# One overflow body for the odd experts, and the squares of a norm summed on VectorE

**Profile.** The page is one execution under the profiler, slowest core; times in us unless marked ns, Lnnn a source line. Parts: engine busy times, 40 slices in busy tenths (PEclk is TensorE's granted clock), DMA queues, the critical chain, the costliest instruction groups (busy, mean ns, idle before and its releaser), DMA issues.

```text
span 1988.0 us, 26850 instructions
## 1 busy us (share of the span) xinstructions
PE 1758.3 (88%) x9475; PEld 1013.3 (51%) x9476; DVE 671.6 (34%) x1423; ACT 521.1 (26%) x1061; POOL 154.1 (8%) x190
## 2 busy tenths in 40 slices
PE   5999899989987998889998599999978999888884
PEld 3766565668754443334433487778933333222222
DVE  3465355445544111011111665673441111111103
ACT  4354444442321111001110454552321111011011
POOL 0053021000000000000000225320000000000000
PEclk9999999999998999999999699999989999999997
DMA  8346565323327999999999443334398999999993
GB/s 319 133 169 208 195 228 179 134 65 96 111 116 281 419 421 421 421 421 421 421 421 420 151 133 94 109 96 134 126 388 332 422 419 420 421 421 421 420 421 132
DMA packets 96051, 550.59 MB, mean 277 GB/s; under 512 B 14162, under 2 KB 15650, under 8 KB 42724
## 3 DMA queue, kind: packets, MB, share of 16 engines
q1 hardware_dynamic: 83108, 526.89, 67.0%
q0 software_dynamic: 4224, 11.35, 2.1%
q10 hardware_dynamic: 8640, 11.28, 1.6%
HBM read 537.15 MB, written 12.32 MB: 276 GB/s over the span
## 4 chain that ended last, share of the span: by engine, by line
PE 62%; DMA 17%; DVE 7%; SPq 6%; ACT 4%; issue 3%; POOL 0%; ACTq 0%; POOLq 0%; DVEq 0%
DMA moe<-in_w_exp_gate_up_dram 15%; PE ps L782 13%; PE ps L495 8%; PE ps L497 8%; PE ps L496 8%; PE ps L798 7%; SPq L414 4%; PE ps L768 3%; PE ps L717 2%; PE ps L644 2%; PE ps L673 2%; PE ps L655 2%; DMA moe<-in_w_mod_dram 1%; SPq L419 1%; PE ps L553 1%
## 5 line engine op out<-in xcount | busy, mean ns | idle before, releaser
L782 PE MATMUL ps<-moe,ht 128*64 128x512 f32 x2048 | 473.6, 600 | 65.6 <-DMA moe<-in_w_exp_gate_up_dram 59.8
L782 PEld LDWEIGHTS ps<-moe,ht 128*64 128x64 f32 x2048 | 137.1, 137 | 392.0 <-issue 270.6
L1640 DVE TENSOR_TENSOR arena<-arena,ps 128x256 f32<-128x256 f32 x64 | 26.9, 421 | 716.0 <-ACT arena L1197 716.0
L495 PE MATMUL ps<-ht_hi,w_hi 128*128 128x512 f32 (+1 forms) x704 | 252.5, 359 | 2.4 <-ACT arena L1086 1.6
L497 PE MATMUL ps<-ht_hi,w_lo 128*128 128x512 f32 (+1 forms) x704 | 243.9, 347 | 0.0
L496 PE MATMUL ps<-ht_lo,w_hi 128*128 128x512 f32 (+1 forms) x704 | 243.8, 346 | 0.0
L798 PE MATMUL ps<-moe,arena 128*64 128x512 f32 x1024 | 233.8, 598 | 1.3
L1297 DVE TENSOR_TENSOR w_lo<-ws,w_hi 128x1024 fp32r<-128x1024 f32 (+1 forms) x122 | 148.2, 1219 | 222.3 <-ACT w_hi L991 222.2
L991 ACT ACTIVATE w_hi<-ws 128x1024 fp32r<-128x1024 f32 (+1 forms) x122 | 125.3, 1027 | 180.1 <-PE ps L497 146.1
L495 PEld LDWEIGHTS ps<-ht_hi,w_hi 128*128 128x128 f32 x704 | 133.5, 190 | 25.1 <-issue 9.2
L497 PEld LDWEIGHTS ps<-ht_hi,w_lo 128*128 128x128 f32 x704 | 133.4, 189 | 16.8
(11 more groups left out here) (250 smaller groups left out, 2055.5 us busy)
## 6 DMA issues: line engine op xcount, KB each, us to landing
moe<-in_w_exp_gate_up_dram SPq DMA_DIRECT2D x256, 1024.0 KB, 23.5
moe<-in_w_exp_down_dram SPq DMA_DIRECT2D x128, 1024.0 KB, 25.1
ws<-in_w_in_dram SPq DMA_DIRECT2D x92, 512.0 KB, 4.2
moe<-in_w_mod_dram SPq DMA_DIRECT2D x29, 1536.0 KB, 6.3
y_rows<-arena ACTq DMA_DIRECT2D x164, 64.0 KB, 5.6
ws<-in_w_branch_dram SPq DMA_DIRECT2D x16, 512.0 KB, 3.5
ws<-in_w_out_dram SPq DMA_DIRECT2D x16, 512.0 KB, 3.6
arena<-in_w_mod_dram SPq DMA_DIRECT2D x3, 1536.0 KB, 20.2
```

Source lines behind the costliest of these rows:

```text
L495: pe.matmul(ps[:, bank, 0:cols], w[:, k, :], a_hi, start=(i == 0), stop=False)
L782: mm = pe.matmul(ps[BLK * j:BLK * j + BLK, 2, :].rearrange("p (g n) -> p g n", g=2), xg[:, k, BLK * s:BLK * s + BLK], w[k // 2][:, k % 2, ...
```

**Old kernel.**

- median of 3 runs: 1990.43 us (1987.48 to 1993.87)
- the profiled execution: 1990.19 us, span 1988.0 us
- TensorE matmul (PE) busy: 1758.3 us, 88%
- VectorE (DVE) busy: 671.6 us, 34%
- ScalarE (ACT) busy: 521.1 us, 26%
- chain that ended last: PE 62%, DMA 17%, DVE 7%, SyncE's queue 6%, ACT 4%, issue 3%
- mean granted TensorE clock: 0.971

**Reference program.**

```python
def rms_norm(x, g):
    y = xf * lax.rsqrt(jnp.mean(xf * xf, axis=-1, keepdims=True) + NORM_EPS)
    return (y * g).astype(x.dtype)
...
    x = x + mx[2] * merge_branches(ya, yb, yc, px['gates'], w_branch[l], w_out[l])
    hx = modulate(rms_norm(x, norm2_g[l]), mx[3], mx[4])
    ...
    def run_block(args):                     # one expert on the rows routed to it
        xb, e = args
        return (jax.nn.silu(xb @ w_gate[e]) * (xb @ w_up[e])) @ w_down[e]
```

**Modification.** The sums of squares: chunk 0 is squared straight into `rs`, VectorE adds the squares of chunks 1 to 7 to it (`add_square`), and TensorE makes one mean product of the sum. This holds for the first norm of layer 0 and the second norm of both layers. The expert loop of TensorE: each round of four experts becomes an inner loop of two halves; experts 0 and 2 each stand under an `If` on the half with an overflow body of their own, the overflow body of experts 1 and 3 stands once, and their main parts stand under an `If` each.

```diff
-            def mean(l, which, c):
+            def mean(l, which):
                 w = width(l) if which != "n1" else NTOK
-                if c == 0:
-                    claim(6)
-                pe.wait_ge(g["sq_done"].sem, g["sq_done"].at(l, which, c))
-                pe.matmul(pv_bank[:, 0:w], mean_w[:, :], sq[c % 3][:, 0:w], start=(c == 0), stop=(c == KC - 1)) \
-                    .then_inc(g["mean_done"].sem, g["mean_done"].tick(l, which, c))
+                claim(6)
+                pe.wait_ge(g["sq_added"].sem, g["sq_added"].at(l, which, KC - 1))
+                pe.matmul(pv_bank[:, 0:w], mean_w[:, :], rs[:, 0:w], start=True, stop=True) \
+                    .then_inc(g["mean_done"].sem, g["mean_done"].tick(l, which, KC - 1))
...
                     free[bank] = (g["added"], (l, n))
-                    if n:
-                        mean(l, "n2", n - 1)
-                mean(l, "n2", KC - 1)
+                mean(l, "n2")
...
+                def overflow(e, ready, places):
                     n = pe.value_load(n_of[0:1, bass.ds(e, 1)], min_val=0, max_val=NTOK)
                     pe.nop(nofuse=True)
                     with pe.If(n > BLK):
...
                 with pe.Fori(0, QUADS) as four:
-                    for s in range(FOUR):
-                        expert(FOUR * four + s, four, s)
+                    with pe.Fori(0, 2) as half:
+                        with pe.If(half < 1):
+                            places = pieces_of(l, 0, four)
+                            overflow(FOUR * four, ("xg_set", gathered + 4 * four + 4), places)
+                            expert(FOUR * four, four, 0, places)
+                        pe.nop(nofuse=True)
+                        with pe.If(half > 0):
+                            places = pieces_of(l, 2, four)
+                            overflow(FOUR * four + 2, ("xg_held", QUADS * FOUR * l + 4 * four + 2), places)
+                            expert(FOUR * four + 2, four, 2, places)
+                        pe.nop(nofuse=True)
+                        odd = pieces_of(l, 1, four, half)
+                        overflow(FOUR * four + 2 * half + 1, ("xg_held", QUADS * FOUR * l + 4 * four + 2 * half + 1), odd)
+                        with pe.If(half < 1):
+                            expert(FOUR * four + 1, four, 1, odd)
+                        pe.nop(nofuse=True)
+                        with pe.If(half > 0):
+                            expert(FOUR * four + 3, four, 3, odd)
+                        pe.nop(nofuse=True)
...
-                    if c >= 3:
-                        act.wait_ge(g["mean_done"].sem, g["mean_done"].at(l, which, c - 3))
-                    nc.scalar.activation(sq[c % 3][:, 0:w], xt[:, c, 0:w], ACT.Square) \
+                    if c >= 4:
+                        act.wait_ge(g["sq_added"].sem, g["sq_added"].at(l, which, c - 3))
+                    nc.scalar.activation((sq[c % 3] if c else rs)[:, 0:w], xt[:, c, 0:w], ACT.Square) \
...
+            def add_square(l, which, c):
+                w = width(l) if which != "n1" else NTOK
+                dve.wait_ge(g["sq_done"].sem, g["sq_done"].at(l, which, c))
+                if c > 1:
+                    dve.wait_ge(g["sq_added"].sem, g["sq_added"].at(l, which, c - 1))
+                v.tensor_tensor(rs[:, 0:w], rs[:, 0:w], sq[c % 3][:, 0:w], ALU.add) \
+                    .then_inc(g["sq_added"].sem, g["sq_added"].tick(l, which, c))
...
+            for c in range(1, KC):
+                add_square(0, "n1", c)
             reciprocal_rms(0, "n1")
...
                     leave_weights(l, ("wo", n))
+                    if n >= 2:
+                        add_square(l, "n2", n - 1)
+                add_square(l, "n2", KC - 1)
```

More of the change, by code:

```diff
@@ L263, in hybrid_block @@
             bias3 {" ".join(f"gu_in{i}{j}" for i in range(2) for j in range(4))} wd_in00 wd_in01 wd_in10 wd_in11 y_saved yo_saved yt_saved yg_got0 yg_got1 yg_got2 yg_got3 out_saved
-            in_turned in_copied prep vec_ready cond_silu cond_turned cond_cols vecs_turned vec_cols sq_done mean_done rstd_sqrt
+            in_turned in_copied prep vec_ready cond_silu cond_turned cond_cols vecs_turned vec_cols sq_done sq_added mean_done rstd_sqrt
             rstd_done norm_mul norm_add h_hi h_lo w_hi_set w_lo_set mt_hi_set mt_lo_set vt_done vt_copied
@@ L280, in hybrid_block, with pieces_of @@
         yg_got = [g[f"yg_got{i}"] for i in range(4)]
+        def pieces_of(l, s, four, half=0):
+            turn = PAIRS * l + 2 * four + s // 2 + half + 1
+            return [(wgu[s % 2][i], gu_in[s % 2][i], turn) for i in range(4)] + [(wd[s % 2][i], wd_in[s % 2][i], turn) for i in range(2)]
         def mod_place(i):
@@ L566, in modt @@
                 free[bank] = (g["mod_summed"], (l, n))
-            def mean(l, which, c):
+            def mean(l, which):
                 w = width(l) if which != "n1" else NTOK
-                if c == 0:
-                    claim(6)
-                pe.wait_ge(g["sq_done"].sem, g["sq_done"].at(l, which, c))
-                pe.matmul(pv_bank[:, 0:w], mean_w[:, :], sq[c % 3][:, 0:w], start=(c == 0), stop=(c == KC - 1)) \
-                    .then_inc(g["mean_done"].sem, g["mean_done"].tick(l, which, c))
-                if c == KC - 1:
-                    free[6] = (g["rstd_sqrt"], (l, which))
+                claim(6)
+                pe.wait_ge(g["sq_added"].sem, g["sq_added"].at(l, which, KC - 1))
+                pe.matmul(pv_bank[:, 0:w], mean_w[:, :], rs[:, 0:w], start=True, stop=True) \
+                    .then_inc(g["mean_done"].sem, g["mean_done"].tick(l, which, KC - 1))
+                free[6] = (g["rstd_sqrt"], (l, which))
             pe.wait_ge(g["mean_in"].sem, 16)
-            for c in range(KC):
-                mean(0, "n1", c)
+            mean(0, "n1")
             pe.wait_ge(g["cond_cols"].sem, g["cond_cols"].at(0))
@@ L771, in gather, with landed, gate_up @@
                         mm.then_inc(g["xg_done"].sem, 1)
-                def gate_up(s, slot, landed, turned):
-                    w = wgu[slot]
+                def landed(piece):
+                    pe.wait_ge(piece[1].sem, 16 * piece[2])
+                def gate_up(s, places, turned):
                     for k in range(KC):
                         if k % 2 == 0:
-                            pe.wait_ge(gu_in[slot][k // 2].sem, landed * 16)
+                            landed(places[k // 2])
                             if s == 0:
@@ L782, in gate_up @@
                             mm = pe.matmul(ps[BLK * j:BLK * j + BLK, 2, :].rearrange("p (g n) -> p g n", g=2), xg[:, k, BLK * s:BLK * s + BLK],
-                                           w[k // 2][:, k % 2, 512 * j:512 * j + 512].rearrange("p (g n) -> p g n", g=2), start=(k == 0), stop=(k == KC - 1))
+                                           places[k // 2][0][:, k % 2, 512 * j:512 * j + 512].rearrange("p (g n) -> p g n", g=2), start=(k == 0), stop=(k == KC - 1))
                             if k % 2 and j:
@@ L790, in turn_h, with down @@
                     mm.then_inc(g["hidt_done"].sem, 1)
-                def down(bank, src, s, landed):
-                    w = wd[s]
+                def down(bank, src, places):
                     for k in range(4):
                         if k % 2 == 0:
-                            pe.wait_ge(wd_in[s][k // 2].sem, landed * 16)
+                            landed(places[4 + k // 2])
                         for j in range(2):
                             mm = pe.matmul(ps[BLK * j:BLK * j + BLK, bank, :], src[:, k % 2, BLK * (k // 2):BLK * (k // 2) + BLK],
-                                           w[k // 2][:, k % 2, 512 * j:512 * j + 512], start=(k == 0), stop=(k == 3))
+                                           places[4 + k // 2][0][:, k % 2, 512 * j:512 * j + 512], start=(k == 0), stop=(k == 3))
                             if k % 2 and j:
@@ L803, in _, with more_slots @@
                 quarters = [slice(MORE * j, MORE * j + MORE) for j in range(4)]
-                def more_slots(more, slot, landed):
+                def more_slots(more, places):
                     pe.wait_ge(g["picko_set"].sem, more + 1)
@@ L822, in more_slots @@
                         if k % 2 == 0:
-                            pe.wait_ge(gu_in[slot][k // 2].sem, landed * 16)
+                            landed(places[k // 2])
                         at = MORE * k
                         for j in range(4):
-                            w = wgu[slot][k // 2][:, k % 2, 512 * (j // 2):512 * (j // 2) + 512].rearrange("p (g n) -> p g n", g=2)
+                            w = places[k // 2][0][:, k % 2, 512 * (j // 2):512 * (j // 2) + 512].rearrange("p (g n) -> p g n", g=2)
                             mm = pe.matmul(ps[quarters[j], 6, 0:256].rearrange("p (g n) -> p g n", g=2), xg_o[:, at:at + MORE],
@@ L834, in more_slots @@
                         if k % 2 == 0:
-                            pe.wait_ge(wd_in[slot][k // 2].sem, landed * 16)
```

(20 more changed lines are left out.)

**Outcome.** Change in run time: +0.64%.

The changed kernel takes 2001.46 us (median of 5, 1999.99 to 2004.95) beside 1990.48 us of the kernel before: a ratio of 1.0064, 95% interval 1.0053 to 1.0075. That is 11.0 us slower, where 6 us faster was forecast. The profiled execution took 2004.95 us (span 2002.5 us), the slowest of its five.

What follows compares the result with a forecast made beforehand. TensorE was taken to pace the output projections and DMA the expert loops. From 1990.48 us, 9.0 - 1.4 = 7.6 us come off the path and jumps add perhaps 1 us: 1984 us, within 1975 to 1998.

Steps and rivals of the forecast that it cites:

- The sums of squares free 6.0 us of TensorE in layer 0, less 0.9 us for an addition.: Output projection before layer 0's second norm: seven interleaved mean products of 0.86 us leave TensorE; one VectorE addition is charged.
- They free 3.0 us in layer 1, less 0.5.: Same stage in layer 1 at half the width: seven products of 0.43 us leave TensorE; one addition costs 0.5 us.
- Together the sums bring about 7.6 us.: Second norms of both layers: 9.0 us freed less 1.4 us for additions; layer 0's first norm gives nothing.
- Jumps cost about 1 us or less, and in a loop that DMA paces they hide.: Expert loops: some seven more jumps per four experts, costing perhaps 1 us in all, only where TensorE is already late.
- The loop is paced by DMA, so that TensorE has time to spare.: Expert loop, 720 to 1094 us: DMA at 421 GB/s, TensorE idle 32 of 374 us; an earlier start ends equally earlier.
- The strongest way to slower.: Both expert loops: jumps to unfetched code stall TensorE some 1 us per expert beyond spare time, about 2040 us; slower 0.16.

**Why the prediction was wrong.**

The main cause of the 11.0 us: in the first round of each layer's expert loop TensorE waits for code between the first and the second expert. The gap is 8.38 us in layer 0 and 8.55 us in layer 1, where the kernel before had 0.0 and 1.67 (and another of 3.38 behind the third expert of layer 1). Because expert 1 was placed behind code that does not run yet (expert 2 and the shared overflow body, about 670 instructions in layer 0 against about 265 before), its instructions had not been loaded. The loops of the two layers became 10.1 and 5.7 us longer. With the changed loop alone the kernel took 2004.84 us, 13.4 more than before. With the block of expert 2 moved behind expert 3 and everything else kept, it took 1987.01 us and the gap was gone.

- *The sums of squares free 6.0 us of TensorE in layer 0, less 0.9 us for an addition.* Right. The experts of layer 0 begin 5.9 us earlier in the changed kernel; over all profiles they begin at 609.1 to 610.3 us in the four kernels with the sums on VectorE and at 613.1 to 615.1 in the four without, 4.4 us apart in the mean. The addition took 0.70 us.
- *They free 3.0 us in layer 1, less 0.5.* Mis-sized. The way from the last branch product to the router went from 33.0 us to 33.6 in the changed kernel, and to 32.1 where the sums were moved but the old loop kept in its place: 0.9 us in place of 2.5. The addition costs what was charged (0.44 us on the chain). Without the mean products the chain of waits leads more often through the weights of the output projection, which are rounded on ScalarE and split on VectorE only when the addition of a chunk is done: three times in both kernels with the moved sums, once before. The rest of the difference to 33.6 is the clock: from 1426 to 1429 us TensorE's granted clock was 0.50 (1.2 GHz) in the changed kernel, its products taking 0.21 us instead of 0.12, about 1.5 us in all. That comes with the loop and not with the sums: the clock falls there in all four kernels with halves, two of which have the means on TensorE, and stays at 1.00 in the four with the old loop. Why is open.
- *Together the sums bring about 7.6 us.* Nearly: with the old loop in its old place they brought 5.5 us, 1984.42 us, ratio 0.9971 (0.9959 to 0.9982).
- *Jumps cost about 1 us or less, and in a loop that DMA paces they hide.* This is the step that failed. I priced a jump by the way on after an overflow body at 878 us, 0.34 us beyond the work queued before it. By then the loop's code had been loaded for rounds; the first round was not looked at, though the stretch of layer 1 that was named as late (1464 to 1541 us) held two gaps behind jumps, 1.67 and 3.38 us. The low price still holds in the changed kernel for later rounds (0.22 us at 885 us). A jump into code never visited costs another thing: a 16 KB packet of instructions. In layer 0 of the changed kernel one came as the gap opened and the next 5.6 us later, and TensorE went on 3 us after that.
- *The loop is paced by DMA, so that TensorE has time to spare.* In part. A gap of 3.25 us, made by 150 dead instructions in the old loop, cost nothing (1992.13 us, ratio 1.0006). The gap of 8.4 us outlasted the loads under way: the rate fell to 33 GB/s, and the slower clock made the next products take 9.58 us in place of 6.87. With the small gap of 1.62 us ahead of it, the first two experts took 48.9 us in place of 35.5, and layer 0's loop became 10.1 us longer.
- *The strongest way to slower.* Right in kind (jumps to code not yet fetched), wrong in shape: I had 1 us for each expert in both layers, 2040 us; it was one large gap in each layer, and nothing in later rounds.

The parts, the loop alone (13.4 us slower) and the sums with the old loop in its old place (5.5 us faster), add up to 7.9 us, and 11.0 were measured. The difference of 3 us is within what the three intervals leave (about 2 to 3 us each), and I give it no cause. One cost of the loop in halves stays unexplained: in single profiles the stretch between the two expert loops takes 368.9 to 371.1 us in all four kernels with halves, the one with the moved block among them, and 364.9 to 368.0 in the four with the old loop.

**What to carry to other kernels.**

A branch can cost what its target's code costs to load: price it in the first visit, not in the steady loop, and place code in the program in the order in which it first runs (moving one block so took the changed kernel from 2001.46 to 1987.01 us). In a loop that DMA paces, a stall seems to be free as long as loads asked for earlier are still under way: 3.25 us cost nothing, 8.38 us did. When a change alters the length of code ahead of a long loop, compare the instruction packets of the loop before and after: here they were 7 against 69.

**What the hardware showed that I had not expected.**

The same loop can be kept or reloaded by its place alone. With 56 instructions fewer ahead of it, layer 0's loop of about 1600 instructions fetched 69 packets of 16 KB instead of 7, and the kernel took 2073.2 us; some 55 dead instructions put back ahead of the loop took it to 1984.42 us. A loop 150 instructions longer, in its old place, took 7 packets, so length alone does not decide. That the moved loop touched one block too many is argued from the counts; the reloading and its cure are shown. It also means that the two halves of this change do not add: the sums on VectorE alone, in front of the old loop, cost 82 us, while in front of the changed loop, which has about 1350 instructions in layer 0 and took 6 packets, they did not.
